# A row budget, moved layer-norm steps and the softmax's last multiplication on ScalarE in a streaming-encoder block with expert rows

### Which function is being tuned?

```
a = rmsnorm(h, norm_mix_g);  z = a @ w_in            # 512 x 2048, all float32
u = silu(layernorm(causal_conv31(glu(zc)) ))         # 1024 channels
y_conv = u @ w_conv_out
y_attn = banded_sink_attention(q, k, v) @ w_attn_out # p = exp(s - m); p = p / (sum(p) + exp(sink - m))
h = h + (sigmoid(g_C) * y_conv + sigmoid(g_A) * y_attn) @ w_out
xn = rmsnorm(h, norm_ffn_g)
# 8 heads: top 16 of 128 keys twice, top 16 of the 256 sums -> 128 of 16384 experts a token
hid = einsum("td,tkd->tk", xn, peer_u[idx]);  act = gelu(hid) * softmax(top)
h = h + einsum("tk,tkd->td", act, peer_v[idx])
out = rmsnorm(h, final_norm_g)
```

### What was edited?

- `until` adds rows only while a budget is over zero. The budget grows by 2.8 rows for each planned unit of group 1, with at most 20 carried over; each row used is taken off it.
- In group 1 the planned time of a visit is 0.6 us longer, the plan lags by 2.0 us, and what follows is shifted by the same ("late"). Planned costs of taps, dense steps, the norm and the ranking are other numbers.
- The convolution's layer norm sums, mean, centring, squares and root are done in the last steps of the attention branch, not in the first of the convolution branch.
- The input's squares and scaling for group 1 are done in group 0's attention branch (they were at its transposes in the convolution branch), and its loads are issued 24 units sooner.
- The reload of x ahead of the output projection is three transfers issued from ScalarE with a semaphore each; it was one from SyncE.
- The softmax's last multiplication is four activations on ScalarE with a scale per row; it was one instruction of VectorE. VectorE's norm comes ahead of the next score.
- In the queries of group 1, VectorE waits only until block 0's heads are all chosen (it was: until block 0's first half is done), and `tops` has two buffers.

```diff
-HEAD_STEPS = 14
+ROWS_PER_UNIT = 2.8
+CARRY = 20.0
+VISIT_US = 0.6
+LAG_US = 2.0
...
             def until(t):
-                nonlocal turns
+                nonlocal turns, budget, upto
+                budget = min(budget, CARRY) + max(0.0, ROWS_PER_UNIT * (t - upto) / g2.unit_us)
+                upto = max(upto, t)
                 while clock < t:
                     turns += 1
-                    if (turns % 5 and step_taps()) or step_rows() or step_taps():
+                    before = used
+                    if (turns % 5 and step_taps()) or (budget > 0 and step_rows()) or step_taps():
+                        budget -= used - before
                         continue
                     break
...
-                    yield (g.t + 100) / 960
+                    yield (g.t + 205) / 960
...
             def norm(g, i):
...
-                attn.did(v.reciprocal(s_inv, s_inv))
-                attn.wait()
-                v.tensor_tensor(g.Sc[:, b, :, lo:], g.Sc[:, b, :, lo:],
-                                s_inv.unsqueeze(2).to_broadcast([P, HG, 2 * P - lo]), ALU.mult).then_inc(p_ready, 1)
+                v.reciprocal(s_inv, s_inv).then_inc(inv_ready, 1)
...
-                per = us / g.visits
+                per = us / g.visits + VISIT_US * g.n
                 for w in range(visits_of(g)):
-                    t = U_GLU * us + (w + 1) * per
+                    t = U_GLU * us + (w + 1) * per + LAG_US * g.n
...
+                    if w % PER_V == QK_V and 1 <= w // PER_V <= 4 * g.nb:
+                        until(t)
+                        norm(g, w // PER_V - 1)
+                        dense_op(t, 0.6)
                     said = visit(g, w)
                     if said is not None and said[0] == "qk":
                         until(t)
                         score(g, said[1])
                         dense_op(t, 4.2)
-                    if w % PER_V == QK_V and 1 <= w // PER_V <= 4 * g.nb:
-                        until(t)
-                        norm(g, w // PER_V - 1)
-                        dense_op(t, 1.8)
...
+                late = visits_of(g) * per - 16 * us + LAG_US * g.n
...
-                    if branch:
-                        while taps is not None:
-                            step_taps()
-                        layer_norm(g, 0)
-                        clock += 7 * fast
...
-                        if branch and (what, it) == ("gate", 0):
-                            until(u * us - 0.6 * us)
+                        if (branch, what, it) == (0, "gate", 7):
+                            while taps is not None:
+                                step_taps()
+                            layer_norm(g, 0)
+                            clock += 7 * fast
+                        elif (branch, what, it) == (0, "branch", 7):
                             layer_norm(g, 1)
                             dense_op(0, 8 * fast)
-                        elif branch and (what, it) == ("gate", 1):
-                            until(u * us - 0.6 * us)
+                        elif branch and (what, it) == ("gate", 0):
+                            until(late + u * us - 0.6 * us)
                             layer_norm(g, 2)
...
-                    t = us * (U_PQ + 2 * it + 3)
+                    t = late + us * (U_PQ + 2 * it + 4)
                     if g.n:
                         until(t)
                     for b in range(2):
                         rank(g, 2 * it + b, 2 + b)
-                    dense_op(t, 12 * g.nb * 0.29 + 1.4)
+                    dense_op(t, 9.2)
                     if g.n:
-                        while passed < 0:
+                        while heads_of_0 < PH:
                             step_rows()
                         choose(1, it)
...
+            def scale_p(g, i):
+                lo, b = P if g.blocks[i // 4] == 0 else 0, i % 2
+                act.wait_ge(inv_ready, g.heads0 + i + 1)
+                for j in range(HG):
+                    ins = act.activation(g.Sc[:, b, j, lo:], g.Sc[:, b, j, lo:], ACT.Copy, scale=soft[:, b, 5, j:j + 1])
+                ins.then_inc(p_ready, 1)
...
+                if g.n:
+                    act.wait_ge(unit_done, g.unit0 + U_OUT - 2)
+                    for bi, m in enumerate(g.blocks):
+                        act.dma_start(g.h[:, bi, :], x[0, m * P:(m + 1) * P, :]).then_inc(x_reloaded[m], 16)
...
-                if i == U_OUT - 2 + NW:
-                    sp.dma_start(g2.h[:, :, :], xt[:, 1:, :]).then_inc(x_reloaded, 16)
```

More of the change, by code:

```diff
@@ L177, in build @@
         cand2 = sb("cand2", [P, TOPK * TOPK])
-        tops = sb("tops", [P, PH, TOPK])
+        tops = sb("tops", [P, 2, PH, TOPK])
         sumv = sb("sumv", [P, TOPK])
@@ L252, in build @@
         x_loaded = [sem(f"x_loaded{m}") for m in range(TB)]
-        consts_loaded, g2b_loaded, gfin_loaded, sk_loaded, x_reloaded = (
-            sem(n) for n in ("consts_loaded", "g2b_loaded", "gfin_loaded", "sk_loaded", "x_reloaded"))
+        consts_loaded, g2b_loaded, gfin_loaded, sk_loaded = (
+            sem(n) for n in ("consts_loaded", "g2b_loaded", "gfin_loaded", "sk_loaded"))
+        x_reloaded = [sem(f"x_reloaded{m}") for m in range(TB)]
         pool_const, dve_const = sem("pool_const"), sem("dve_const")
@@ L260, in build @@
             sem(n) for n in ("sum_step", "mu_done", "centred", "squared", "sq_used", "var_done", "lnstd_done", "ln_step", "silu_done"))
-        attn_step, negmax_ready, exp_done, p_ready = (
-            sem(n) for n in ("attn_step", "negmax_ready", "exp_done", "p_ready"))
+        attn_step, negmax_ready, exp_done, inv_ready, p_ready = (
+            sem(n) for n in ("attn_step", "negmax_ready", "exp_done", "inv_ready", "p_ready"))
         mul_step, mix_done, h_added = sem("mul_step"), sem("mix_done"), sem("h_added")
@@ L447, in mix @@
                             if branch and (it, u) == (0, 0):
-                                ln_mean(g)
-                            if branch and (it, u) == (1, 0):
                                 ln_var(g)
@@ L456, in mix @@
                         i += 1
+                        if branch == 0 and it == 6:
+                            ln_mean(g)
                         if branch and g.n == 0 and it == 3:
@@ L598, in evacuate_T, with input_scale @@
                     v.tensor_scalar(to[:, k, :], PS[:, bank, 0:g.t], scale[:, k:k + 1], None, ALU.mult).then_inc(free[bank], 1)
-            def input_T(g):
+            def input_scale(g):
                 v.wait_ge(x_squared, g.blocks[-1] + 1)
@@ L607, in input_T @@
                      .then_inc(scaled, 1)
+            def input_T(g):
                 if g.n == 0:
@@ L655, in choose @@
                 heads.did(v.max_index(sumi[:, 8:16], sumv[:, 8:16], cand2[:, :]))
-                heads.did(v.tensor_copy(tops[:, h, :], sumv[:, :]))
+                heads.did(v.tensor_copy(tops[:, m % 2, h, :], sumv[:, :]))
                 heads.wait()
@@ L674, in gate_shift @@
             def gate_shift(m):
-                gate_steps.did(v.tensor_copy(rs[:, 0, :], tops[:, :, 0]))
+                top = tops[:, m % 2, :, :]
+                gate_steps.did(v.tensor_copy(rs[:, 0, :], top[:, :, 0]))
                 gate_steps.wait()
-                v.tensor_tensor(tops[:, :, :], tops[:, :, :], rs[:, 0, :].unsqueeze(2).to_broadcast([P, PH, TOPK]),
-                                ALU.subtract).then_inc(sub_ready, 1)
+                v.tensor_tensor(top, top, rs[:, 0, :].unsqueeze(2).to_broadcast([P, PH, TOPK]), ALU.subtract)\
+                 .then_inc(sub_ready, 1)
             def gate_norm(m):
                 v.wait_ge(gexp_done, m + 1)
-                gate_steps.did(v.tensor_reduce(rs[:, 0, :], tops[:, :, :], AX.X, ALU.add))
+                gate_steps.did(v.tensor_reduce(rs[:, 0, :], tops[:, m % 2, :, :], AX.X, ALU.add))
                 gate_steps.wait()
@@ L685, in gate_norm @@
                 gate_steps.wait()
-                v.tensor_tensor(gates[:, :].rearrange("p (h k) -> p h k", h=PH), tops[:, :, :],
+                v.tensor_tensor(gates[:, :].rearrange("p (h k) -> p h k", h=PH), tops[:, m % 2, :, :],
                                 rs[:, 1, :].unsqueeze(2).to_broadcast([P, PH, TOPK]), ALU.mult).then_inc(gate_step, 1)
@@ L692, in h_of @@
                 return g.h[:, bi, :]
+            used = 0
+            budget = 0.0
+            upto = 0.0
             def u_row(m, n):
+                nonlocal used
+                used += 1
                 s, before = row_slot(m, 0, n)
@@ L726, in _ @@
             chosen = 0
-            passed = -1
+            heads_of_0 = 1
             ended = -1
@@ L734, in block_rows @@
             def block_rows(m):
-                nonlocal passed, ended
+                nonlocal heads_of_0, ended
                 g, bi = of_block(m)
@@ L754, in block_rows @@
                         choose(0, h + 1)
+                        heads_of_0 = h + 2
                         if h + 1 == PH - 1:
@@ L776, in block_rows @@
```

(66 more changed lines are left out.)

### What did one profiled run look like?

One profiled execution on the slowest core, in us unless ns is written; L12 is line 12 of the kernel. 1 busy time (PEld: TensorE's weight loads), 2 busy tenths in 40 slices (PEclk: granted clock), 3 DMA queues, 4 the chain that ended last, 5 costly groups with the idle time before them and its releaser, 6 DMA issues.

```text
span 3657.5 us, 23429 instructions
## 1 busy us (share of the span) xinstructions
PE 2164.2 (59%) x8363; PEld 1367.5 (37%) x8363; DVE 2809.3 (77%) x3528; ACT 266.8 (7%) x597; POOL 971.8 (27%) x1032
## 2 busy tenths in 40 slices
PE   8998899999999879898000255500035550003665
PEld 7987865655555548665000122200012220001221
DVE  2711387678986868666999988899998889998776
ACT  2111102320020000100000000000000000000000
POOL 0000021011212323200333333333333334333332
PEclk9999999999999989999555577755567775556777
DMA  8887899468889999951899999999999999999998
GB/s 278 251 290 232 274 365 358 161 226 289 301 324 358 409 408 412 409 195 58 355 428 427 427 427 427 427 416 427 428 416 427 427 427 411 427 427 428 427 427 341
DMA packets 371603, 1314.54 MB, mean 359 GB/s; under 512 B 20208, under 2 KB 237600, under 8 KB 238624
## 3 DMA queue, kind: packets, MB, share of 16 engines
q0 software_dynamic: 147456, 1073.81, 70.8%
q1 hardware_dynamic: 113792, 128.10, 10.6%
q10 hardware_dynamic: 110240, 111.16, 9.4%
HBM read 1308.79 MB, written 4.19 MB: 359 GB/s over the span
## 4 chain that ended last, share of the span: by engine, by line
DMA 41%; PE 39%; DVE 16%; issue 2%; POOL 1%; ACT 1%; SPq 0%; DVEq 0%; POOLq 0%; ACTq 0%
PE PS L333 30%; DMA ring<-in_peer_u,idx 17%; DMA ring<-in_peer_v,idx 17%; DVE ring L697 7%; DVE PS L708 5%; PE PS L550 5%; DMA raw<-in_w_in 5%; PE PS L472 2%; DMA B<-in_x 1%; POOL ring L1310 1%; PE PS L316 1%; DMA raw<-in_peer_w_q 0%; PE PS L375 0%; PE PS L405 0%; PE PS L390 0%
## 5 line engine op out<-in xcount | busy, mean ns | idle before, releaser
L550 PE MATMUL PS<-ring,O 128*128 128x512 f32 x768 | 559.6, 896 | 1358.6 <-DMA ring<-in_peer_v,idx 1358.6
L697 DVE SCALAR_TENSOR_TENSOR ring<-ring,PS 128x2048 f32<-128x2048 f32 x512 | 1161.2, 2286 | 61.4 <-DMA ring<-in_peer_u,idx 41.3
L708 DVE SCALAR_TENSOR_TENSOR PS<-ring,hact,PS 128x2048 f32<-128x2048 f32 x412 | 970.2, 2355 | 244.0 <-DMA ring<-in_peer_v,idx 193.2
L1310 POOL DMA_INDIRECT ring<-in_peer_u,idx x512 | 491.3, 960 | 1730.9 <-DVE ring L697 1186.9
L550 PEld LDWEIGHTS PS<-ring,O 128*128 128x128 f32 x768 | 214.2, 293 | 1703.4 <-DMA ring<-in_peer_v,idx 1441.7
L1310 POOL DMA_INDIRECT ring<-in_peer_v,idx x512 | 479.5, 936 | 925.2 <-DVE PS L708 420.4
L333 PE MATMUL PS<-B,raw 128*128 128x384 f32 x1856 | 618.8, 492 | 25.7 <-DMA raw<-in_w_in 25.2
L333 PEld LDWEIGHTS PS<-B,raw 128*128 128x128 f32 x1856 | 352.3, 192 | 274.0 <-DMA raw<-in_w_in 27.3
L333 PE MATMUL PS<-ring,raw 128*128 128x128 f32 x2880 | 335.0, 279 | 23.5 <-DMA raw<-in_w_in 10.5
L333 PEld LDWEIGHTS PS<-ring,raw 128*128 128x128 f32 x2880 | 330.0, 195 | 27.1 <-DMA raw<-in_w_in 11.6
L472 PE MATMUL PS<-raw,A 128*128 128x256 f32 x768 | 174.4, 390 | 24.3 <-DVEq L1024 21.2
(11 more groups left out here) (217 smaller groups left out, 1145.3 us busy)
## 6 DMA issues: line engine op xcount, KB each, us to landing
raw<-in_w_in ACTq DMA_DIRECT2D x58, 1024.0 KB, 8.6
raw<-in_w_in SPq DMA_DIRECT2D x58, 1024.0 KB, 7.1
raw<-in_w_out SPq DMA_DIRECT2D x16, 1024.0 KB, 10.7
raw<-in_w_out ACTq DMA_DIRECT2D x16, 1024.0 KB, 13.9
raw<-in_peer_w_q SPq DMA_DIRECT2D x16, 1024.0 KB, 5.6
raw<-in_peer_w_q ACTq DMA_DIRECT2D x16, 1024.0 KB, 5.5
raw<-in_w_attn_out SPq DMA_DIRECT2D x8, 1024.0 KB, 8.2
raw<-in_w_attn_out ACTq DMA_DIRECT2D x8, 1024.0 KB, 6.6
```

Of the source, the lines that this page charges most:

```text
L550: ins = pe.matmul(PS[:, b, :], diag[:, j % DG, :], ring[:, s, b * 512:(b + 1) * 512], start=j == 0, stop=j == HK // VP - 1)
L697: v.scalar_tensor_tensor(out=ring[:, s, :], in0=ring[:, s, :], scalar=1.0, in1=xy, op0=ALU.mult, op1=ALU.mult, accum_out=hid[:, n:n + 1]). ...
L708: v.scalar_tensor_tensor(out=xy, in0=ring[:, s, :], scalar=hact[:, n:n + 1], in1=xy, op0=ALU.mult, op1=ALU.add).then_inc(slot_used[s], 1)
L1310: pool.indirect_dma_start(ring[:, s, :], None, table[0], bass.IndirectOffsetOnAxis(idx[:, m, n:n + 1], 0)).then_inc(gathered[s], 16)
```

### How long did it take before?

| what | value |
|---|---|
| median of 3 runs | 3659.58 us |
| profiled execution: time, span | 3659.32 us, 3657.5 us |
| PE, DVE, ACT, POOL busy | 59%, 77%, 7%, 27% of the span |
| gathered rows | 1024, 1073.81 MB, 70.8% of 16 DMA engines |
| HBM read | 1308.79 MB, mean 359 GB/s |
| chain of waits by engine | DMA 41%, PE 39%, DVE 16% |

### What did the forecast say?

The prediction took TensorE to bound group 1's dense work and row gathers, 2.47 us a row, the time after it; 20 + 25 + 5 + 25 = 75 us off 3660 gave 3585 us, with 3525 to 3645 us for 8 in 10.

### Faster or slower?

The edit saved 1.5% of the run time.

The changed kernel takes 3604.87 us (median of 3 runs, 3603.83 to 3605.35) where the kernel before took 3659.58 us: ratio 0.9846, 95% interval 0.9823 to 0.9868, so 55 us less. Three lines of its page come first (the span is 3602.0 us, a slice 90.05 us).

The account below looks back on a forecast made before the run.

Parts of the forecast that it names:

- The weights crowded out by rows: Group 1's dense work, 1020 to 1150 us: a budget of 2.8 rows per unit gives back most of TensorE's loss, some 20 us.
- The reload of x: Reload standing 41.82 us in the chain of waits: split by block and issued from ScalarE, first third sooner, 25 us.
- Rows moved forward: Idle DMA from 1600 to 1760 us: rows held back by the budget fill part of it, 10 rows, 25 us.
- The moved steps and the softmax: Layer norm reductions moved a few units ahead and the 1225 ns multiplication taken off VectorE: little, 5 us.
- The other side: After the dense work: 25 held-back rows added, dense work only 40 us shorter, 3682 us; slower by over 0.2%: 0.12.

### Why was the prediction right, and which of its steps failed?

The forecast was 3585 us (3525 to 3645), and the kernel took 3604.87. The direction, the range and the frame held: the end is the end of the dense work plus 2.47 us for every row not yet used. Eight kernels with spans from 3602 to 3672 us obey it within 6 us. Inside that frame the forecast added up 20 us for weights no longer crowded out, 25 us for the reload of x, 5 us for moved steps and the softmax, and 25 us for rows moved forward. None of the three large terms came about as it was argued. That the total was 20 us off and no more is in part luck.

**The main cause** is the new plan of VectorE's instruction order, the row budget together with the longer planned clock and the other planned costs. Put alone into the kernel before, it gives 3626.21 us against 3663.97 on the same chip, ratio 0.9895: 38 of the 55 us. Group 1's dense work, from its first matmul to its last query matmul, took 1252.2 us before, 1212.4 with the plan alone and 1212.8 with the whole change. So the moved steps and the split reload gave nothing in group 1. The other 17 us are group 0's: group 1's dense work starts 16.7 us sooner in the trace of the changed kernel, and not sooner with the plan alone.

The parts of the plan need each other. With the budget alone added to the kernel before, group 1's dense work is 29 us shorter, but 16 rows are left over at its end, which cost 39.5 us. With the budget alone taken out of the changed kernel, that work is 8.5 us shorter than before and 6 rows of block 1, 15 us, are already used. With both, in the changed kernel, it is 39 us shorter and no row is left over.

**The weights crowded out by rows (20 us forecast).** This step failed. In 1020 to 1150 us TensorE ran 401 matmuls instead of 367, but in the 130 us behind that 333 instead of 362: the loss had moved, and over the 260 us together little of it is gone. The budget held no row back there: over the mixing's last 16 units GpSimd issued 65 gathers instead of 61, and with the budget alone these units took 210.2 us against 210.6 before. They gained 11 us in the changed kernel, and 5 us or more in each of the six kernels that have the new planned costs of taps, dense steps and ranking; what of it did that stays open. The larger loss was behind them, in the output projection, which took 216 us before and 183 after. There VectorE's fixed order put rows ahead of the additions that free TensorE's banks. TensorE waited for it: 34.7 us of waits before and 9.5 after, and a granted clock of 0.93 that became 0.98. With the budget alone the stage took 187 us, and with the budget taken out of the changed kernel 210 us again.

**The reload of x (25 us forecast).** This step failed too: the transfer's length in the chain of waits, 42 us, was taken for what a split would save. Its first third was not there much sooner, as the three parts landed 27.8 to 30.9 us after their issue. With the budget alone x came in one transfer of 42.6 us, and the output projection took 187 us all the same. With the whole plan alone it came in one of 29.2 us and the stage took 184.5 us; with the split it took 183.4. So the split is worth about 1 us in this stage. The longest halt of TensorE before, 12.4 us, was five rows that VectorE had planned between the landing of x and its first addition; in the changed kernel VectorE waits for x behind those rows, the addition follows at once, and the halt is 6.2 us. What made the transfer shorter is not shown; it was not the budget alone. The forecast's 45 us for these two terms met 44 us in the trace, for other reasons, and that is luck.

**Rows moved forward (10 rows, 25 us forecast).** No row came forward. The budget held 9 rows back until the queries (239 used there, 248 before), and the idle stretch of the queries took 17 rows instead of 8. At the last query matmul both kernels have used 256. Block 1's first row still came after all its heads were chosen, at 1690.7 us (1746.7 before). There was some room, as with the budget taken out 262 rows were used by that point. These 25 us are more than the 20 us that the forecast had too many; group 0's gain, not forecast, made up for most of them.

**The moved steps and the softmax (5 us forecast).** The softmax's part was rightly small: with the multiplication back on VectorE the kernel takes 3612.02 us, ratio 0.9861 against 0.9846, and the intervals overlap. The attention is no faster, 207.7 us against 206.7. The moved input steps of group 1 were not priced at all. With them put back where they were, group 1's dense work starts 12.1 us later and the time is 10 us longer in the medians, 8 by the ratios, whose intervals overlap, so it is the trace that shows it: three squares of 2.0 us, a table load of 1.28 us and three scalings of together 3.7 us stood between group 0's matmuls and group 1's transposes. Some 4 us of group 0 come in the first eight units of its convolution branch, out of which the layer norm was moved: they take 32 to 33 us in the five kernels with that move and 36 us in the three without. The 3 us at the very start were not run by themselves: group 0 reached its GLU at 53.8 to 56.3 us in the five traces with the new order of ScalarE's first steps and at 57.1 to 59.6 us in the three with the old one.

**The other side.** The forecast named rows held back and added after the dense work as the way to be slower. That is real, and the change avoids it by its other half. The budget alone gives 3672.64 us, slower than before (ratio 1.0026, 1.0016 to 1.0037). Without the stretch of the planned clock the changed kernel takes 3641.75 us, with 13 rows left over. The planned clock is stretched by 41 us, 4 units of budget or an estimated 11 rows, and that makes the balance even at 256. The budget's own worth in the changed kernel is therefore only some 15 us (3619.45 without it, ratio 0.9879 with an interval that just overlaps that of the change): 33 us of TensorE less 6 rows of 2.47 us. The split of the reload, the layer norm's move and the earlier start of block 1's rows in the queries were not run by themselves.

### What carries over to other kernels?

When one engine's fixed order interleaves a transfer-bound stream with another engine's hand-offs, write the time as the end of the dense work plus the cost of each stream item left over, and read both from the trace: a limit on the stream helps only if the items it holds back are used in another gap. A transfer's length in the chain of waits is not what its split gives back: here a stage took 187 us behind a transfer of 42.6 us and 184.5 us behind one of 29.2 us. Before crediting a gain to a window of fixed times, look at the windows behind it, as a loss can move with the work. Squares, a table load and scalings that stand between two phases of TensorE can be worth their whole length when they are done some units ahead (here 12 us).

### What did the runs show of the hardware?

In this case halts of TensorE cost more than their length. In the output projection the same 832 matmul records took 183.08 us at a mean granted clock of 0.93 and 175.58 us at 0.98, that is with less time at 1.2 GHz and more at 2.4 GHz, so 25 us of waits came with 7.5 us of slower matmuls.

A load of three blocks of x (3 MB) beside the gathers, with the DMA engines at a share of 1.03, landed 41.8 us after its issue in one trace, 42.6 us in a second and 29.2 us in a third. Split in three, its parts landed nearly together, after 27.8 to 30.9 us.
